# A fused encoder layer on eight cores: the FFN's down product two steps behind the up product, the final norm's two tiles interleaved, one transpose moved

### What is the reference?

```python
h = layer_norm(ALPHA * h + mix)                  # h1, 256 own rows and 2 halo rows
u = h @ w_up + b_up                              # to 2 x 2816
u = causal_dwconv(u, fconv_w, fconv_b)           # width 3, hence the 2 halo rows
val, gate = jnp.split(u, 2, axis=-1)
ffn = (jax.nn.gelu(gate) * val) @ w_down + b_down
out = layer_norm(ALPHA * h + ffn)
```

### What was edited?

The number of slots for the hidden halves becomes HID = 3, and in step t TensorE makes the up products of t and then the down product of t-2; the last two down products follow behind the loop. An eleventh slot for split weights is taken from a place that is free by then; the distance between a piece of weights and the one that overwrites it is now 11 instead of 10. The transpose of the second h1 tile goes between the two column halves of the halo's output projection, and VectorE's low half of that tile stands between the two halves of the halo's sums. In the final norm VectorE adds the down product of tile 1 between the two passes of tile 0's norm, and the last pass of tile 1 is cut into two column halves, each stored by its own DMA.

```diff
-FFN_SLOTS = 10
+FFN_SLOTS = 11
+HID = 3
...
-    ffn_at = [R_RING + 8192 * s for s in range(3)] + [R_HT + 8192 * s for s in range(7)]
+    ffn_at = [R_RING + 8192 * s for s in range(3)] + [R_HT + 8192 * s for s in range(7)] + [R_GW]
...
-            for i in range(2):
-                sp.wait_ge(y_ready, i + 1)
-                sp.dma_start(out[bass.ts(i, P), :], RES[i]).then_inc(out_stored, 16)
-            sp.wait_ge(out_stored, 32)
+            sp.wait_ge(y_ready, 1)
+            sp.dma_start(out[bass.ts(0, P), :], RES[0]).then_inc(out_stored, 16)
+            for half in range(2):
+                at = bass.ts(half, D // 2)
+                sp.wait_ge(y_ready, 2 + half)
+                sp.dma_start(out[bass.ts(1, P), at], RES[1][:, at]).then_inc(out_stored, 16)
+            sp.wait_ge(out_stored, 48)
...
             def hidden_high(t):
                 act.wait_ge(product_done, t + 1)
-                if t >= 2:
-                    act.wait_ge(down_done, t - 1)
-                nc.scalar.activation(hid_hi[:, t % 2, :], conv[:, 1, t % 2, :], ACT.Copy
+                if t >= HID:
+                    act.wait_ge(down_done, t - HID + 1)
+                nc.scalar.activation(hid_hi[:, t % HID, :], conv[:, 1, t % 2, :], ACT.Copy
                                      ).then_inc(hid_hi_done, 1)
...
                     for half, ready in enumerate(((half_mixed, 1), (mixed, 3))):
                         at = bass.ts(half, D // 2)
+                        if half:
+                            turn_low(1)
                         dve.wait_ge(*ready)
...
-                if i:
-                    turn_low(i - 1)
+                if i == 1:
+                    turn_low(0)
                 layer_norm(res, r, i, gain1, shift1, (var1, rstd1), i + 1, h1_ready)
...
             dve.wait_ge(carried2, 2)
-            for i in range(2):
+
+            def add_down(i):
                 dve.wait_ge(down_tile, i + 1)
                 own.did(v.tensor_tensor(out=RES[i], in0=RES[i], in1=pair[2 + i][:, :], op=ALU.add))
                 own.wait()
-                mean_and_var(RES[i], P, i, var2)
-                layer_norm(RES[i], P, i, gain2, shift2, (var2, rstd2), i + 1, y_ready)
+
+            def centre(i):
+                dve.wait_ge(var2, i + 1)
+                own.did(v.scalar_tensor_tensor(RES[i], RES[i], mean_var[:, i, 0:1], gain2[:, :], ALU.subtract,
+                                               ALU.mult))
+                own.wait()
+
+            def scale(i, parts):
+                dve.wait_ge(rstd2, i + 1)
+                for part in range(parts):
+                    at = bass.ts(part, D // parts)
+                    v.scalar_tensor_tensor(RES[i][:, at], RES[i][:, at], rstd[:, i, :], shift2[:, at], ALU.mult,
+                                           ALU.add).then_inc(y_ready, 1)
+
+            add_down(0)
+            mean_and_var(RES[0], P, 0, var2)
+            centre(0)
+            add_down(1)
+            scale(0, 1)
+            mean_and_var(RES[1], P, 1, var2)
+            centre(1)
+            scale(1, 2)
...
             mix(2, (0,))
+            turn_h1(1)
             mix(2, (1,))
-            turn_h1(1)
             turn_h1(2)
...
             for t in range(NF):
                 up_product(t, 0)
                 up_product(t, 1)
-                if t:
-                    down_product(t - 1)
-            down_product(NF - 1)
+                if t >= HID - 1:
+                    down_product(t - HID + 1)
+            for t in range(NF - HID + 1, NF):
+                down_product(t)
```

More of the change, by code:

```diff
@@ L264, in program @@
     conv = m.at(R_WXL + 16448, "conv", [2, 2, OWN])
-    hid_hi = m.at(R_WXL + 20544, "hidden_hi", [2, OWN], F32R)
-    hid_lo = m.at(R_WXL + 22592, "hidden_lo", [2, OWN], F32R)
-    ffn_vec = m.at(R_WXL + 24640, "ffn_vectors", [FW + 2, 2 * NF])
+    hid_hi = m.at(R_WXL + 20544, "hidden_hi", [HID, OWN], F32R)
+    hid_lo = m.at(R_WXL + 23616, "hidden_lo", [HID, OWN], F32R)
+    ffn_vec = m.at(R_WXL + 26688, "ffn_vectors", [FW + 2, 2 * NF])
     ident = m.little("ident", [P])
@@ L1263, in _ @@
                 dve.wait_ge(hid_hi_done, t + 1)
-                v.tensor_tensor(out=hid_lo[:, t % 2, :], in0=gate, in1=f32(hid_hi[:, t % 2, :]), op=ALU.subtract
+                v.tensor_tensor(out=hid_lo[:, t % HID, :], in0=gate, in1=f32(hid_hi[:, t % HID, :]), op=ALU.subtract
                                 ).then_inc(hid_lo_done, 1)
             dve.wait_ge(carried2, 2)
-            for i in range(2):
+            def add_down(i):
                 dve.wait_ge(down_tile, i + 1)
@@ L1485, in down_product @@
                 for i in range(2):
-                    g = (hid_hi[:, t % 2, bass.ts(i, P)], hid_lo[:, t % 2, bass.ts(i, P)])
+                    g = (hid_hi[:, t % HID, bass.ts(i, P)], hid_lo[:, t % HID, bass.ts(i, P)])
                     for x, w, first in ((g[0], w_hi, t == 0), (g[0], w_lo, False), (g[1], w_hi, False)):
```

### What does the profiler show before the change?

One profiled execution on the slowest core, in us unless ns is written; L12 is line 12 of the kernel. 1 busy time (PEld: TensorE's weight loads), 2 busy tenths in 40 slices (PEclk: granted clock), 3 DMA queues, 4 the chain that ended last, 5 costly groups with the idle time before them and its releaser, 6 DMA issues.

```text
span 625.9 us, 8676 instructions; the slowest of 8 cores (620.9 to 625.9 us)
## 1 busy us (share of the span) xinstructions
PE 531.0 (85%) x3151; PEld 473.9 (76%) x3151; DVE 466.0 (74%) x725; ACT 314.8 (50%) x489; POOL 289.0 (46%) x360
## 2 busy tenths in 40 slices
PE   0578888886999978689968889968899999999990
PEld 0478777686879868568857888868899999999970
DVE  4889898998687595751268855569988889888846
ACT  2446676968487552521256552036465555555510
POOL 4777959967361295162023322003554544554402
PEclk9869989989899998999999979979999999999996
DMA  8903060000002314412012135046565555565301
GB/s 228 327 24 102 0 203 0 1 1 2 0 1 81 114 34 136 135 30 105 8 35 69 35 119 184 0 165 193 158 196 181 192 175 195 176 198 172 131 1 67
DMA packets 18368, 65.29 MB, mean 104 GB/s; under 512 B 2179, under 2 KB 2579, under 8 KB 18326
## 3 DMA queue, kind: packets, MB, share of 16 engines
q1 hardware_dynamic: 18326, 64.75, 32.4%
HBM read 63.69 MB, written 1.05 MB: 103 GB/s over the span
## 4 chain that ended last, share of the span: by engine, by line
PE 51%; DVE 19%; POOL 13%; issue 7%; ACT 6%; DMA 3%; SPq 1%; POOLq 0%; DVEq 0%; ACTq 0%
PE pair L183 12%; PE pair L184 11%; PE pair L185 11%; PE pair L1490 9%; PE pair L1443 6%; POOL z L541 3%; DVE xc L964 2%; POOL hT_lo L554 2%; DMA z<-in_x 2%; DVE neg_max L1158 2%; POOL state L590 2%; POOL rstd L527 2%; POOL xc_lo L582 2%; DVE h_part L951 1%; DVE ring_lo L916 1%
## 5 line engine op out<-in xcount | busy, mean ns | idle before, releaser
L183 PE MATMUL pair<-h1T_hi,ffn_hi 128*128 128x258 f32 x352 | 100.7, 286 | 0.5 <-DVE h1T_lo L1205 0.5
L184 PE MATMUL pair<-h1T_lo,ffn_hi 128*128 128x258 f32 x352 | 100.1, 285 | 0.0
L185 PE MATMUL pair<-h1T_hi,ffn_lo 128*128 128x258 f32 x352 | 100.1, 284 | 0.0
L547 POOL TENSOR_TENSOR ffn_lo<-raw,ffn_hi 128x1024 fp32r<-128x1024 f32 x20 | 49.0, 2449 | 64.8 <-ACT ffn_hi L716 64.8
L716 ACT ACTIVATE ffn_hi<-raw 128x1024 fp32r<-128x1024 f32 x66 | 69.5, 1055 | 13.1 <-DMA raw<-in_weights 12.9
L183 PEld LDWEIGHTS pair<-h1T_hi,ffn_hi 128*128 128x128 f32 x352 | 67.4, 191 | 1.5 <-DVE h1T_lo L1205 0.6
L184 PEld LDWEIGHTS pair<-h1T_lo,ffn_hi 128*128 128x128 f32 x352 | 67.7, 192 | 0.9
L185 PEld LDWEIGHTS pair<-h1T_hi,ffn_lo 128*128 128x128 f32 x352 | 67.2, 191 | 0.0
L183 PE MATMUL pair<-hT_hi,wxl_hi 128*128 128x384 f32 (+2 forms) x160 | 58.5, 365 | 4.3 <-DVE wxl_lo L916 2.6
L916 DVE TENSOR_TENSOR ffn_lo<-raw,ffn_hi 128x1024 fp32r<-128x1024 f32 x46 | 56.1, 1223 | 5.5 <-ACT ffn_hi L716 5.5
L184 PE MATMUL pair<-hT_lo,wxl_hi 128*128 128x384 f32 (+2 forms) x160 | 57.6, 360 | 0.0
(11 more groups left out here) (200 smaller groups left out, 1500.6 us busy)
## 6 DMA issues: line engine op xcount, KB each, us to landing
raw<-in_weights SPq DMA_DIRECT2D x95, 512.0 KB, 4.1
z<-in_x SPq DMA_DIRECT2D x16, 512.0 KB, 8.5
gain<-in_ln_g SPq DMA_DIRECT2D x2, 512.0 KB, 6.3
shift<-in_ln_b SPq DMA_DIRECT2D x2, 512.0 KB, 6.7
out<-z SPq DMA_DIRECT2D x2, 512.0 KB, 2.6
gain<-in_ln_in_g SPq DMA_DIRECT2D x1, 512.0 KB, 11.0
shift<-in_ln_in_b SPq DMA_DIRECT2D x1, 512.0 KB, 12.6
b_out<-in_b_out SPq DMA_DIRECT2D x1, 512.0 KB, 4.4
```

The lines of the kernel that those rows point to most:

```text
L183: pe.matmul(out, w_hi, x_hi, start=start, stop=False)
L184: pe.matmul(out, w_hi, x_lo, start=False, stop=False)
L185: return pe.matmul(out, w_lo, x_hi, start=False, stop=stop)
L547: g.tensor_tensor(out=lo, in0=raw[:, j % RAW_SLOTS, :], in1=f32(hi), op=ALU.subtract).then_inc(w_lo_pool, 1)
```

### What were the times without the change?

| | us |
|---|---|
| median of 3 runs | 627.87 (627.83 to 627.93) |
| the profiled execution, its own time | 627.74 |
| its span, slowest core (all: 620.9 to 625.9) | 625.9 |
| TensorE busy | 531.0 (85%) |
| VectorE busy | 466.0 (74%) |
| ScalarE busy | 314.8 (50%) |
| GpSimd busy | 289.0 (46%) |
| mean granted TensorE clock, slowest core | 0.955 |

### What was expected?

TensorE was taken to bound the kernel from 450 us to the last up product. The terms 4.8 + 0.8 + 0.6 gave 6.2 us, of which 6.0 was kept: 621.9 us, range 620.0 to 625.0.

### Did it help?

Faster: a run takes 1.1% less time than it did.

The changed kernel takes 620.0 us (619.91 to 620.44, 4 runs). The kernel before takes 627.85 us; its four runs spread from 625.44 to 627.93. The ratio is 0.9886, with a 95% interval from 0.9862 to 0.991: 1.1% faster. The profiled execution took 620.01 us; the spans of its cores are 615.4 to 618.2 us, where those of before were 620.9 to 625.9.

The account below looks back on a forecast made before the run.

Parts of the forecast that it names:

- The term of the lag: FFN: TensorE's three waits for `hidden_lo`, before the first, second and last down products, all go: minus 4.8 us.
- The strongest way to the other side: FFN with 11 slots: ScalarE stands 2.3 us every step, VectorE comes late, about 632 us; slower had chance 0.04.
- absorbed: FFN: ScalarE's 2.3 us stand costs nothing, as pieces are needed over a step later and ScalarE has 4 us spare.
- The halo's path: Before the halo's norm: moved transpose adds some 1.2 us of TensorE work, low half leaves; start within 0.2 us, counted zero.
- The final norm: End of kernel: tile 1's 1.14 us sum moves under GpSimd's `rstd` of tile 0, minus 0.8; halved store, minus 0.6.
- the halved store: Kernel's end: last store starts after half of the 1.28 us pass, the rest half as long: minus 0.6 us, estimated.

### Why was the prediction right, and where its sizes were off?

The direction and the cause were right: 621.9 us was forecast and 620.0 measured, on the lower edge of the range, 620.0 to 625.0; the gain was 7.85 us where 6.0 was forecast.

The main cause of the outcome is the lag. In the kernel before, TensorE stood still three times for the low half of the hidden columns: ahead of the first, the second and the last down product (so on the slowest core and most others; one core has a fourth wait of 0.92 us in the middle, one has only two). With the down product two steps behind, each of these times is filled with up or down products that are ready. From the halo's transposes to the last matmul of the down product the kernel before takes 197.25 us (median of the cores) and the changed one 191.55; with the lag alone, and the other two parts of the change undone, 191.7 and 192.1 us on the two cores at full clock. With only the lag undone the three waits are back, 3.0 us in all on one core, and at a granted clock of 0.81 that stretch is 3.5 us longer than with it.

**The term of the lag was too small: 4.8 us taken, 5.7 measured.** The forecast took the length of the waits from the list. A wait there runs from the end of the last matmul to the start of the next, but matmuls in a stream overlap by 0.16 us (pairs of 0.63 us start every 0.47), and the first pair behind a gap takes 0.54 us. So the last wait, listed as 1.53 us, moved the work by 1.76. The second, listed as 1.59, put 10.41 us between the first two down products where the later ones follow every 8.56: 1.85. The slowest core's stage is 5.45 us longer than the changed kernel's median, which leaves 1.84 for the first wait, listed as 1.63. On the four cores whose list has 4.4 us the stage is 196.8 to 197.3 us all the same; what they have beyond three such excesses lies ahead of the first down product, where the granted clock fell to about 0.5 for some us on every core and came back to 1.00 at different moments, and no run isolates it. At a granted clock of 0.81 the lag gave 3.5 us: the first two waits are shorter there, 0.92 and 0.58 us on one core, and the last, which stands where the clock is back at 1.00, is 1.53 as before.

**The strongest way to the other side did not come.** The forecast named it as a risk that ScalarE stands 2.3 us in every step for the down product whose weights it overwrites, and TensorE loses half a microsecond by it. In the changed kernel ScalarE has no listed wait for a down product between 450 and 600 us on four cores, and 2.9 to 4.0 us in two or three waits on the other four. That it now comes to these pieces behind TensorE fits another row, though no run shows it by itself: its waits for the up product, 28.7 us over 34 times in the kernel before, are down to 0.8 on the slowest cores. With ten slots instead of eleven it did wait 15.4 us for down products, its waits for the weights' DMA were 6.8 instead of 23.1 us, and TensorE waited for neither. So "absorbed" was right for what was tried, but the stand that was to be absorbed hardly occurs.

**The halo's path was counted as zero and costs 0.3 us.** The forecast weighed TensorE's transposes against VectorE's low half, which leaves the path. The start of the halo's first pass came out as forecast: 38.75 us behind the start of the output projection before, 38.57 after. The forecast left out GpSimd. With the low half gone from between the halo's statistics and its norm, GpSimd's `rstd` runs beside VectorE's first pass and takes 1.38 us instead of 0.56, and the last pass waits 0.53 us for it, which is more than the 0.2 us won (on one core `var_eps` was the long one instead, and the wait 0.83). With the transpose alone put back, `rstd` takes 0.56 us again, and from the start of the output projection to the halo's transposes it is 40.1 to 40.2 us instead of 40.4 to 40.5 on cores at full clock.

**The final norm: 1.4 us forecast, 1.2 measured** (14.5 to 13.35 us from the last matmul to the end; 13.3 with the norm changed alone). Inside the norm it is 0.65 us instead of 0.8 (12.34 us from the first sum to the last pass before, 11.69 after): the sum of tile 1 takes 1.22 us where VectorE had been idle for 0.83, so tile 0's last pass starts 0.4 later behind its centring than before, and tile 1's last pass takes 1.41 us in two halves instead of 1.28 in one. Behind the last pass 2.6 us remain instead of 3.0, so by the trace the halved store gave 0.4 instead of 0.6.

**What the sum leaves over.** 5.7 + 1.2 - 0.3 is 6.6 us, and the medians of the times differ by 7.85. In the profiled pair of executions the rest is visible: the slowest core of the kernel before began the output projection at 373.0 us and that of the changed kernel at 371.6, while the medians of all cores are 370.9 and 371.35. The code ahead of that point is the same, and the kernel before also has one run of 625.44 us, 2.4 below its others. That this rest of about 1.2 us is the slowest core's luck is argued from this spread, not shown; no run isolated it. The median core's span fell by 5.75 us only, from 622.85 to 617.1. So the forecast's gain of 6.0 us is near what a typical core gained, and the time came out on the edge of the range in part by this rest, which the forecast did not contain.

### What carries over to other kernels?

Where one engine is busy throughout, gains lie at the start and the end of its stretch: a consumer that runs one more step behind fills the waits there, at the price of one more slot for its input, and the steady state, which had no gap, is not touched. The list of TensorE's waits was a lower bound here; the distance of starts, compared with that in a stream, gives the cost. Before a VectorE instruction is moved off a path, look at what GpSimd ran beside it, and beside what it will run now.

### What did the runs show of the hardware?

Small GpSimd instructions mostly took as long as the VectorE instruction beside them, or nearly, where that one had two inputs from SBUF. In the changed kernel `var_eps` (128x1) took 1.31 us beside the centring pass of 1.29 us; `rstd` took 0.57 us beside the sum of 1.22 us that takes its second input from PSUM:

```profile
606.75 1.29 DVE L1282 SCALAR_TENSOR_TENSOR z<-z,mean_var,gain 128x1024 f32<-128x1024 f32 x1
606.80 1.31 POOL L529 TENSOR_SCALAR var_eps<-mean_var 128x1 f32<-128x1 f32 x1 [9.11 <-DVE mean_var L928]
608.07 1.22 DVE L1277 TENSOR_TENSOR z<-z,pair 128x1024 f32<-128x1024 f32 x1
608.19 0.57 POOL L531 TENSOR_TENSOR rstd<-var_eps,minus_half 128x1 f32<-128x1 f32 x1
```

So the sum of tile 1 could be put beside tile 0's `rstd` at no cost to it, while the halo's first pass could not. The Trainium skill, page "SBUF — State Buffer", section "Who interferes with whom", says that a VectorE instruction with two SBUF inputs contends with a GpSimd instruction that reads SBUF, and one with at most one SBUF input, outside the modes in which VectorE takes both port pairs, does not. These four rows and the halo's 0.56 and 1.38 us agree with it. One row does not fit a simple reading of overlap: the halo's own `var_eps` took only 0.21 us on seven cores of the changed kernel, though on the slowest it started at 410.22, 0.05 us behind the first pass of 410.17. On core 0 it also started 0.05 us behind the first pass (408.52 and 408.47) and took 1.30 us. What decides between the two the rows do not show; one of the two GpSimd instructions was long on each of the eight cores.

In the FFN of the profiled executions of the comparison the granted clock read 1.00 (450 to 600 us, all cores); in the experiments it read 0.81 for most of that time on most cores. The kernel before took 627.85 us in the comparison and 640.8 to 653.1 beside the experiments. The waits at the start of the FFN shrank with the lower clock and the one at its end, where the clock read 1.00 again, did not: so the lag gave 5.7 us in the comparison and 3.5 in the experiments.
